# Transposes of the second branch placed in pairs between its last four gate tiles

## The diff under test

The transposes go in four pairs, and a gate tile follows each pair. The list of places gets the same order. The readers' code is the same; VectorE and ScalarE each still take their own tiles in the same order.

```diff
-            items += [("mg2", i, "A") for i in range(4)] + [("yT", i, "V") for i in range(8)]
-            items += [("mg2", i, "A") for i in range(4, 8)]
+            items += [("mg2", i, "A") for i in range(4)]
+            for i in range(4):
+                items += [("yT", 2 * i, "V"), ("yT", 2 * i + 1, "V"), ("mg2", 4 + i, "A")]
             continue
...
             pe.wait_ge(ynorm, 4)
-            for m in range(KT):
-                gi = place[("yT", m)]
-                freed(pe, gi)
-                for i in range(NC_LAT):
-                    ins = tr(bk(gi)[:, P * i:P * i + P], ytok[:, i, P * m:P * m + P], ident[:, :])
-                last_of(ins, gemm_done)
-            for m in range(4, KT):
-                tile_w3("mg2", m, h_high2, hT_low)
+            for pair in range(4):
+                for m in (2 * pair, 2 * pair + 1):
+                    gi = place[("yT", m)]
+                    freed(pe, gi)
+                    for i in range(NC_LAT):
+                        ins = tr(bk(gi)[:, P * i:P * i + P], ytok[:, i, P * m:P * m + P], ident[:, :])
+                    last_of(ins, gemm_done)
+                tile_w3("mg2", 4 + pair, h_high2, hT_low)
```

## What the kernel has to compute

```python
def ssd_out(y, xh, d_skip, z, norm_g):
    b, l = z.shape[:2]
    y = (y + d_skip[:, None] * xh).reshape(b, l, D_SSD)
    return rmsnorm(y * jax.nn.silu(z.astype(F32)), norm_g).astype(z.dtype)

def merge_branches(branches, gate_pre, w_branch, w_out):
    br = jnp.stack(branches, axis=-2)
    proj = jnp.einsum('blid,ide->blie', br, w_branch)
    gate = jax.nn.sigmoid(gate_pre.astype(F32)).reshape(proj.shape).astype(proj.dtype)
    return (gate * proj).sum(axis=-2) @ w_out
```

## The kernel as it stood

| | before |
|---|---|
| time, median of 3 (us) | 1697.07 |
| lowest and highest (us) | 1694.17, 1697.77 |
| profiled execution, own time (us) | 1695.01 |
| its span (us) | 1693.4 |
| TensorE busy in the span | 1552.6 us (92%) |
| VectorE, ScalarE, GpSimd busy | 50%, 24%, 34% |
| TensorE busy in the 12 us from 846 to 858 | 6.75 us |
| VectorE busy in the same 12 us | 10.20 us |
| GpSimd busy in the same 12 us | 12.00 us |

### One profiled run, no edit

How to read it: one execution, slowest core, us unless ns; L and a number is a source line. 1 busy time by engine, 2 the same in 40 slices (tenths; PEclk the granted TensorE clock), 3 DMA queues, 4 the chain that set the end, 5 groups by cost and what they waited for, 6 DMA issues and landing times. The chain is left out here.

```text
span 1693.4 us, 25261 instructions
## 1 busy us (share of the span) xinstructions
PE 1552.6 (92%) x9877; PEld 1035.4 (61%) x9878; DVE 851.5 (50%) x1309; ACT 401.4 (24%) x758; POOL 576.0 (34%) x438
## 2 busy tenths in 40 slices
PE   4999998999999898889989999895999999999992
PEld 2688544678788786555668768663444544444441
DVE  2798512552436685336846774715333333333334
ACT  2432103443001122651300010016222211122221
POOL 2333221124643322436474464702222221222222
PEclk9999999999999998889989999996999999999996
DMA  9212612001221213328222421615999999999984
GB/s 332 100 50 100 149 55 82 13 1 50 99 100 51 101 51 149 118 81 306 92 89 90 163 81 63 226 62 158 411 430 428 428 428 430 427 430 429 428 357 155
DMA packets 67006, 329.96 MB, mean 195 GB/s; under 512 B 3933, under 2 KB 4301, under 8 KB 53889
## 3 DMA queue, kind: packets, MB, share of 16 engines
q1 hardware_dynamic: 58896, 294.66, 44.4%
q0 software_dynamic: 7632, 34.33, 5.9%
q10 hardware_dynamic: 416, 0.14, 0.0%
HBM read 311.98 MB, written 17.13 MB: 194 GB/s over the span
## 5 line engine op out<-in xcount | busy, mean ns | idle before, releaser
L588 POOL TENSOR_TENSOR ring_low<-arena,w_high 128x1024 fp32r<-128x1024 f32 x104 | 265.6, 2560 | 338.1 <-DVE w_high L1575 320.6
L1235 PE MATMUL bank<-arena 128*64 128x512 f32 x1056 | 234.5, 593 | 8.8 <-DMA arena<-in_w_exp_up_dram 7.3
L904 PE MATMUL bank<-hT_low,w_high 128*128 128x512 f32 x576 | 227.1, 394 | 0.0
L1575 DVE CAST w_high<-arena 128x1024 fp32r<-128x1024 f32 x100 | 99.7, 1006 | 179.8 <-PE bank L904 115.2
L1235 PEld LDWEIGHTS bank<-arena 128*64 128x64 f32 x1056 | 75.0, 137 | 162.1 <-issue 144.1
L904 PE MATMUL bank<-h_high,w_high 128*128 128x512 f32 x384 | 152.3, 397 | 0.6 <-DVE arena L1796 0.6
L904 PE MATMUL bank<-h_high,ring_low 128*128 128x512 f32 x384 | 150.8, 393 | 0.0
L1688 DVE SCALAR_TENSOR_TENSOR arena<-arena,vec 128x512 f32<-128x512 f32 (+1 forms) x156 | 133.5, 856 | 5.5
L1213 PEld LDWEIGHTS bank<-arena 128*128 128x128 bf16 x3264 | 103.5, 99 | 34.3 <-issue 34.3
L779 POOL TENSOR_TENSOR arena<-arena 64x1024 f32<-64x1024 f32 x33 | 77.8, 2358 | 136.1 <-DVE arena L2131 136.1
L904 PEld LDWEIGHTS bank<-hT_low,w_high 128*128 128x128 f32 x576 | 110.0, 191 | 22.6 <-issue 0.5
(11 more groups left out here) (403 smaller groups left out, 2729.1 us busy)
## 6 DMA issues: line engine op xcount, KB each, us to landing
arena<-in_w_exp_gate_dram SPq DMA_DIRECT2D x32, 2048.0 KB, 17.8
arena<-in_w_exp_up_dram SPq DMA_DIRECT2D x32, 2048.0 KB, 20.1
arena<-in_w_exp_down_dram SPq DMA_DIRECT2D x32, 2048.0 KB, 19.3
arena<-in_w_in_dram SPq DMA_DIRECT2D x22, 2048.0 KB, 7.7
arena<-in_w_ada_dram SPq DMA_DIRECT2D x12, 2048.0 KB, 9.0
y_scr<-arena POOLq DMA_DIRECT2D x49, 256.0 KB, 7.9
arena<-in_w_branch_dram SPq DMA_DIRECT2D x6, 2048.0 KB, 7.7
arena<-a_scr POOLq DMA_DIRECT2D x4, 2048.0 KB, 8.5
```

The source lines that it names most:

```text
L588: g.tensor_tensor(raw_tile(u, ring_low), raw_tile(u), hi_slot(u).bitcast(f32), ALU.subtract).then_inc(w_lo, 1)
L904: ins = mm(bk(gi)[:, 0:n_tok], a[:, k, :], b, start=k + j == 0, stop=(k, j) == (KT - 1, 2))
L1235: ins = mm(bank[1 + j][at:at + BS, :], xg[:, k, :], w[:, k, :], start=k < 2, stop=k >= KT - 2)
L1575: v.tensor_copy(hi_slot(u), raw_tile(u)).then_inc(w_hi, 1)
```

## A guess before measuring

TensorE was taken to bound the kernel where the change acts; ending the gate tiles 9.9 us earlier, less a wait of about 0.8 us, leaves 9.1 us. Forecast 1688.0 us, 8 times in 10 between 1685.0 and 1691.5.

## Measured

The edit hardly moved the run time (-0.47%).

The kernel went from 1696.11 us (median of 7 runs, 1691.29 to 1699.99) to 1687.91 us (median of 7, 1684.72 to 1690.26). The ratio is 0.9953, with a 95% interval of 0.9942 to 0.9965: 8.0 us faster, by that ratio. The span of the profiled execution fell from 1693.4 to 1686.3 us. The lines of the kernel after are numbered one or two higher: L905 is a tile's matmul, L1139 a transpose, L1938 VectorE's read of a transposed tile, L1580 its cast, L1576 the cast of weights, L589 and L596 GpSimd's low parts.

The account below looks back on a forecast made before the run.

Parts of the forecast that it names:

- TensorE bounds this stretch and what it gains is kept: Stretch 877 to 905: TensorE busy for all 28 us; 9.1 us gained there, with nothing later taking it back.
- it waits for places: Block of eight transpose tiles: from the fifth on, each needs a PSUM place that VectorE has still to empty.
- 7.2 us between the first transpose and gate tile 4 are waiting: From 847.79 to 858.87 pass 11.1 us; the transposes need about 3.8, the other 7.2 are waiting for PSUM places.
- the fall of the clock costs another 2.7 us: Behind the transposes the granted clock is 0.86 over 19 us, which costs another 2.7 us.
- with pairs all places are free in time and the clock stays up: A 5.4 us gate tile follows each pair; VectorE needs about 2.9 us a pair, up to 5 us where slowed.
- TensorE is through with the gate tiles at 873.2: End of the gate tiles: 847.8 + 3.8 + 21.6 = 873.2, 9.9 us earlier than before.
- late low weights take 0.8 us back: First branch tile: its low weights are ready at 874.0, so TensorE waits about 0.8 us, leaving 9.1 us.
- the low weights could come late for each branch tile: Eight branch tiles: weights 1.8 us late each, 14.4 us lost against 9.1 won, 1702.4 us; slower given 0.03.

## Looking back

### Why the prediction was right, and which term was off

The main cause: TensorE stood still for PSUM places while VectorE cast each transposed tile before it read the next, and its clock fell meanwhile. With the transposes in pairs between the gate tiles, the time from the first transpose to the first matmul of the branch projection fell from 35.05 to 27.24 us, 7.8 of the 8.0 us that the kernel gained (ratio 0.9953, 0.9942 to 0.9965). The lower clock was 2.0 us of it, by a kernel in which spare matmuls filled the waits. Point by point:

- That TensorE bounds this stretch and what it gains is kept. Right: 7.8 us at the branch projection, 7.6 us at the last matmul of the expert loop. Forecast were 9.1 us.
- That it waits for places. Right, and shown from the other side: with TensorE's order untouched, and only VectorE reading all eight tiles before it casts any, the branch projection starts 8.4 us earlier and the kernel's ratio to before is 0.9957. The gate tiles between the transposes are one way to give VectorE time; taking its casts from between its reads is another. What the prediction did not ask is why a cast took 1.8 us: GpSimd was making low weights beside it. When it had done with them the cast took 0.7 us and the reads came 1.4 us apart in place of 2.5, by the trace before; no run tested this alone.
- That 7.2 us between the first transpose and gate tile 4 are waiting. The size holds (11.08 us against 3.7 us for all transposes and the switches now), but its name was too simple: the brackets add up to 0.21 + 1.83 + 1.83 + 1.38 + 0.38 = 5.6 us, 0.9 us more were two groups of transposes at the lower clock (1.11 against 0.66 us each), and 0.7 us more that four groups stood alone (0.66 us each at the full clock, where four transposes in the row of sixteen take 0.48).
- That the fall of the clock costs another 2.7 us. Right in kind, a little large. With spare matmuls filling the waits, which stayed as long, the clock stayed at 1.00 and the branch projection started 2.0 us earlier; the ratio was 0.9988 (0.9977 to 0.9998). The 2.7 us came from a window that opens at 858.00, 0.87 us ahead of the first matmul of gate tile 4, so a part of them, 0.4 us by our estimate at half the clock, had been counted in the 7.2 us already.
- That with pairs all places are free in time and the clock stays up. Right: no transpose waits for a place and the granted clock is 1.00. VectorE was held 5.2 us by the first pair (849.15 to 854.31), 3.3 by the second and 2.9 by each of the last two, and a gate tile of 5.4 us lies between two pairs.
- That TensorE is through with the gate tiles at 873.2. It was at 873.34. The forecast 9.9 us over before were 9.5 us, because before the last gate tile was done at 882.84 and not at 883.1: the cast that I read it from starts a little after the tile ends.
- That late low weights take 0.8 us back. This term was mis-sized. It takes 873.34 to 875.07, 1.7 us. The prediction had VectorE through with the last tile at 870.2, the last operand part done at 871.6 and the low weights after another 2.39 us, at 874.0. VectorE was through at 870.5; the last operand part took 1.67 us in place of 1.38 and was done at 872.2; the low weights took 2.80 us, to 875.0. The durations had been taken where VectorE's weight casts came singly after waits for TensorE. With the new order those waits are over before VectorE gets there, and its weight casts run in a row beside GpSimd's last operand part and its low weights, which both grow longer. With four transposes, two gate tiles, twice, the branch projection did not wait, and started 1.4 us sooner.
- That the low weights could come late for each branch tile, the way to a slower kernel. Not seen: only the first waits, for GpSimd makes a tile in up to 2.8 us and TensorE uses one in 5.4. The 1.8 us a tile of this rival rested on no row.

The time of 1688.0 us met the measured 1687.91 closer than its terms deserve. The gain was forecast at 9.1 us and the medians of seven runs differ by 8.2 (8.0 by the ratio); it was taken from 1697.07 us, the median of three runs, where seven give 1696.11. One error of 0.9 us and one of 1.0 us cancel, which is luck.

The Trainium skill, "TensorE: Matmul & The Clock Gate", section "What's actually happening", names two states of the array's clock, 1.2 GHz when it has been idle and 2.4 GHz when busy. By that rule, the rows agree: before the change the granted clock was 0.50 from 858.0 to 863.2 us, behind the waits, which is the lower level, and it was 1.00 there with the same waits filled. The Trainium skill, "SBUF — State Buffer", section "Who interferes with whom", says that VectorE's casts can take the port pair that it shares with GpSimd, and that whichever starts second is blocked for the whole instruction. By that rule, the rows agree: the 128x512 cast took 0.43 us with GpSimd idle and up to 1.85 us beside its weight subtractions, while the read from PSUM took 0.74 us in both cases. The weight cast that began at 872.72, while a subtraction ran from 872.21 to 875.01, ended at 875.56, 0.55 us behind it.

### What to carry to other kernels

Where a tile waits for a buffer, look at what its reader does between two reads: here a cast behind a read of 0.74 us set the pace, at 1.8 us beside GpSimd's work and 0.7 us later, and moving the casts behind the reads was worth as much (ratio 0.9957) as reordering TensorE's work (0.9953). Count short waits of TensorE twice, once as waits and once for the clock at which the work behind them runs. And when a block of work is moved later, follow its last output through every engine to its first use, with the durations that hold where the engines will then overlap: four pairs left 1.6 us of idleness that two fours did not.

### What the runs showed of the hardware that was not expected

The clock fell in the kernel before although no wait was longer than 1.83 us: it was half from 853.40 on, 0.3 us into the third wait, and before that lay only waits of 0.21 and 1.83 us with 0.66 us of transposes behind each. One wait of 1.57 us behind 25 us of unbroken work (875.07, kernel after) did not bring it down: the matmuls behind it last 0.39 to 0.50 us. Nor did the five waits of 1.3 us in sum in the kernel whose VectorE reads all tiles before it casts them.

Two executions of the changed kernel with the same 27.2 us in this stretch had spans of 1686.3 and 1690.3 us. Most of the difference is one later wait, for the last of the small loads of the router's weights and biases, by the rows of TensorE's timeline in the first and in the second:

```profile
1090.90 1.12 PE L1167 MATMUL bank<-arena 128*64 128x512 f32 x1 [4.26 <-DMA arena<-in_b_route_expert_dram]
```

```profile
1094.88 1.12 PE L1167 MATMUL bank<-arena 128*64 128x512 f32 x1 [8.54 <-DMA arena<-in_b_route_expert_dram]
```

All six traces have this wait, between 3.65 and 8.54 us. No kernel with an earlier load was run; the wait stands on TensorE's path and may be a good part of why runs of one kernel spread over some microseconds, which is argued from these two traces only.
